# Output-projection tiles begun inside two attention stages, and input loads on one queue in order of need

## What was changed

The stick-breaking stage ends with a pair of heads written out apart: while pair 7 goes through its element-wise steps, TensorE multiplies output tiles 0 and 1 with the seven finished k-tiles, and tile 2 after the running sums; pair 7's values go to bank 0. The sliding stage puts six k-tiles of tile 0 into its chunks 5 to 7, and of tiles 1 to 3 between the last transposes. The out stage then does the missing k-tiles. The weights of those tiles are split inside the attention stage (`ahead`). Every out stage is now written out and not looped. At the start SyncE issues all of x, the first two pieces and the tables, in one order; GpSimd's loads for the modulation wait until x is there; the first two pieces' matmuls are interleaved by halves.

```diff
+    for st in plan.stages:
+        if st.kind == "out":
+            st.ahead, st.done, st.banks = {"sb": (3, (7, 7, 7, 0), (7, 6, 2, 3)), "sw": (4, (7, 7, 7, 7), (6, 1, 2, 3)),
+                                           "o0": (2, (0, 0, 0, 0), (0, 1, 2, 3)),
+                                           "o1": (2, (0, 0, 0, 0), (0, 1, 2, 3))}[st.w]
...
-            for k in range(2):
-                sp.dma_start(x[:, k, :], a["x"][:, k, :]).then_inc(x_in[k], 16)
+            first_piece(0)
+            rows(0)
+            first_piece(1)
+            rows(4)
+            sp.dma_start(kf[:, :], a["shape_table"][:, 0:N_F * P]).then_inc(const_in, 16)
+            sp.dma_start(krows, a["shape_table"][:, N_F * P:]).then_inc(const_in, 16)
...
+                if half_ == 0:
+                    pool.wait_ge(xup_done, START + KT)
...
+                    project(pe, *half(st, 0), ps[:, 0, :], act_h, act_l, ks=range(0, 4), norm=m)
                 bank_free(1)
                 project(pe, *half(st, 1), ps[:, 1, :], act_h, act_l, ks=range(0, 4))
+                if f == 0:
+                    project(pe, *half(st, 0), ps[:, 0, :], act_h, act_l, ks=range(4, 8), norm=m)
                 pe.wait_ge(const_in, 16 * 2)
                 mean(st.norm, 4)
...
-                pair(7, False)
+                out = st.following
+                scores(7)
+                pe.wait_ge(B.vl, START + 8)
+                out_part(out, 0, range(0, 7))
+                out_part(out, 1, range(0, 7))
+                running_sums(7, 0)
+                running_sums(7, 1)
+                pe.wait_ge(both[0].e2, START + 8)
+                out_part(out, 2, range(0, 4))
+                attend(7, 0, 0)
+                out_part(out, 2, range(4, 7))
+                attend(7, 1, 0).then_inc(B.pv, 1)
...
+                    if c == 5:
+                        pe.wait_ge(w.qs, base.qs + 9)
+                    if c > 4:
+                        out_part(st.following, 0, (range(0, 2), range(4, 5), range(5, 6))[c - 5])
                     if c:
                         turned(c - 1, 1)
...
+                    if c == 5:
+                        out_part(st.following, 0, range(2, 4))
...
+                pe.wait_ge(w.pe, base.pe + 8 * 7 + 4)
+                out_part(st.following, 1, range(0, 6))
                 turned(7, 0)
+                pe.wait_ge(w.pe, base.pe + 8 * 8)
+                out_part(st.following, 2, range(0, 6))
                 turned(7, 1)
+                out_part(st.following, 3, range(0, 6))
                 values(7)
+                for t in range(4):
+                    out_part(st.following, t, range(6, 7))
...
+            def out_part(st, t, ks):
+                oh, ol, ready = out_operands(st)
+                project(pe, *half(st, t), ps[:, st.banks[t], :], oh, ol, ks=ks, ready=ready)
...
+                for t in range(4):
+                    pe.wait_ge(xup_done, START + 8 * r + t - 3)
...
+                    project(pe, *half(st, t), ps[:, st.banks[t], :], oh, ol, ks=range(st.done[t], KT),
+                            ready=ready if t == 0 else None,
+                            ctx_args=(ps[:, 4 + t, 0:CTX], actc_h, actc_l) if st.ctx else None)
+                for t in range(4, 8):
...
@@ ScalarE, last pair of stick-breaking, after weights(i, 0) and weights(i, 1); VectorE likewise with split_lo
+                    else:
+                        split_hi(act, *half(st.following, 2))
                     act.wait_ge(B.pv, START + i + 1)
-                    act.activation(o_h[:, i, :], ps[:, 6, :], ACT.Copy).then_inc(B.oh, 1)
+                    act.activation(o_h[:, i, :], ps[:, 6 if nxt else 0, :], ACT.Copy).then_inc(B.oh, 1)
@@ ScalarE, out stage; VectorE likewise with split_lo
-                    if n < 6 or more(st):
+                    if n + 2 >= st.ahead and (n < 6 or more(st)):
                         split_hi(act, *half(st, n + 2))
                     if st.tail:
                         gained_hi(st.tail, n)
```

More of the change, by code:

```diff
@@ L518, in _, with first_piece, rows @@
             sp.dma_start(columns[:, :], a["columns"]).then_inc(columns_in, 16)
-            for k in range(2):
-                sp.dma_start(x[:, k, :], a["x"][:, k, :]).then_inc(x_in[k], 16)
+            def first_piece(t):
+                slot, _ = half(stages[2], t)
+                sp.dma_start(raw[:, t, :].rearrange("p (k n) -> p k n", k=KT),
+                             w_gate_up[0][0][:, :, t * D_FF:t * D_FF + P]).then_inc(landed[slot], 16)
+            def rows(first):
+                for k in range(first, first + 4):
+                    sp.dma_start(x[:, k, :], a["x"][:, k, :]).then_inc(x_in[k], 16)
+            first_piece(0)
[4 more added lines that the diff above has]
+            sp.dma_start(krows, a["shape_table"][:, N_F * P:]).then_inc(const_in, 16)
             def ring_load(st, src, t, it=0):
@@ L532, in _ @@
                     wgu, wd = w_gate_up[st.layer][st.j], w_down[st.layer][st.j]
-                    with sp.Fori(0, FT // 2) as i:
+                    if st.n["ffn"] == 0:
+                        for t in (2, 3):
+                            ring_load(st, wgu[:, :, (t % 2) * D_FF + P:(t % 2) * D_FF + 2 * P], t)
+                    with sp.Fori(1 if st.n["ffn"] == 0 else 0, FT // 2) as i:
                         for t in range(4):
@@ L731, in ffn @@
                 bank_free(0)
-                project(pe, *half(st, 0), ps[:, 0, :], act_h, act_l, norm=m)
+                if f:
+                    project(pe, *half(st, 0), ps[:, 0, :], act_h, act_l, norm=m)
+                else:
+                    project(pe, *half(st, 0), ps[:, 0, :], act_h, act_l, ks=range(0, 4), norm=m)
                 bank_free(1)
                 project(pe, *half(st, 1), ps[:, 1, :], act_h, act_l, ks=range(0, 4))
+                if f == 0:
+                    project(pe, *half(st, 0), ps[:, 0, :], act_h, act_l, ks=range(4, 8), norm=m)
                 pe.wait_ge(const_in, 16 * 2)
@@ L813, in running_sums, with attend @@
                     last.then_inc(both[e].cum, 1)
-                def attend(i, e):
+                def attend(i, e, bank=6):
                     pe.wait_ge(both[e].wl, START + i + 1)
@@ L819, in attend @@
                         vz = [t[:, j, e * P:(e + 1) * P] for t in (sbvz_l, sbvz_h)]
-                        last = three_pass(pe, ps[:, 6, j * P:], vz[0], vz[1], sw_l[e][:, off[j]:off[j] + n],
+                        last = three_pass(pe, ps[:, bank, j * P:], vz[0], vz[1], sw_l[e][:, off[j]:off[j] + n],
                                           sw_h[e][:, off[j]:off[j] + n], e == 0 and j == 0,
@@ L823, in attend, with pair @@
                     return last
-                def pair(i, nxt):
+                def pair(i):
                     scores(i)
                     pe.wait_ge(B.vl, START + i + 1)
-                    if nxt:
-                        project(pe, *loop_half(st, 0, i + 1), ps[:, 7, :], act_h, act_l)
+                    project(pe, *loop_half(st, 0, i + 1), ps[:, 7, :], act_h, act_l)
                     pe.wait_ge(B.ol, START + i)
-                    if nxt:
-                        project(pe, *loop_half(st, 1, i + 1), ps[:, 6, :], act_h, act_l)
+                    project(pe, *loop_half(st, 1, i + 1), ps[:, 6, :], act_h, act_l)
                     running_sums(i, 0)
                     running_sums(i, 1)
[L835 to L838, removed]
+                    pe.wait_ge(B.qs, START + i + 2)
+                    project(pe, *loop_half(st, 2, i + 1), ps[:, 7, :], act_h, act_l)
+                    pe.wait_ge(B.ks, START + i + 2)
                     attend(i, 0)
-                    if nxt:
-                        v_transposes(i + 1)
+                    v_transposes(i + 1)
                     attend(i, 1).then_inc(B.pv, 1)
@@ L853, in stick_breaking @@
                 with pe.Fori(0, 7) as i:
-                    pair(i, True)
-                pair(7, False)
+                    pair(i)
+                out = st.following
[10 more added lines that the diff above has]
+                attend(7, 1, 0).then_inc(B.pv, 1)
             def sliding(st):
@@ L1278, in differential, with out_operands @@
                 means(7)
+            def out_operands(st):
+                return {"sb": (o_h, o_l, (B.ol, START, 1)), "sw": (sw.o_h, sw.o_l, (S.ol, S.base.ol, 1)),
+                        "o0": (act_h, act_l, (A.fl, START, 2)), "o1": (act_h, act_l, (G.fl, G.base.fl, 1))}[st.w]
+            def out_part(st, t, ks):
+                oh, ol, ready = out_operands(st)
+                project(pe, *half(st, t), ps[:, st.banks[t], :], oh, ol, ks=ks, ready=ready)
             def out_projection(st):
                 r = st.n["res"]
[L1282 to L1291, removed]
+                oh, ol, ready = out_operands(st)
+                for t in range(4):
+                    pe.wait_ge(xup_done, START + 8 * r + t - 3)
+                    if st.ctx:
```

(28 more changed lines are left out.)

## The program it belongs to

```python
for i in range(DEPTH):                                   # first block
    x = x + 0.5 * swiglu(rms_norm(x, norm_gains[i, 0]), ffn_w_gate_up[i, 0], ffn_w_down[i, 0])
    h = rms_norm(x, norm_gains[i, 1])
    x = x + (stick_breaking_attention(h, ...) if i % 2 == 0 else sliding_window_attention(h, ...))
    x = x + 0.5 * swiglu(rms_norm(x, norm_gains[i, 2]), ffn_w_gate_up[i, 1], ffn_w_down[i, 1])

# both attentions end the same way
return o.reshape(b, s, 16 * 64) @ w_out                  # the "out" stage: 1024 -> 1024
```

## The kernel as it stood

| What | us |
|---|---|
| median of 3 runs (lowest, highest) | 2905.16 (2901.25, 2907.8) |
| the profiled execution: its own time | 2902.49 |
| the profiled execution: its span | 2900.5 |
| TensorE busy, in all (share) | 2768.1 (95%) |
| TensorE busy in 0 to 20 us | 0.00 |
| TensorE busy in 615 to 640 us, the end of stick-breaking | 12.87 of 25 |
| granted clock there, by 5 us | 0.97, 0.50, 0.50, 0.67, 1.00 |
| TensorE busy in 1525 to 1580 us, the end of the sliding stage | 35.91 of 55 |
| granted clock there, by 5 us | 1.00, 0.95, 0.71, 0.97, 0.50, 0.85, 1.00, 0.68, 0.64, 0.70, 0.62 |

### Profiler output for the unedited kernel

The page is one execution under the profiler, slowest core; times in us unless marked ns, Lnnn a source line. Parts: engine busy times, 40 slices in busy tenths (PEclk is TensorE's granted clock), DMA queues, the critical chain, the costliest instruction groups (busy, mean ns, idle before and its releaser), DMA issues.

```text
span 2900.5 us, 38451 instructions
## 1 busy us (share of the span) xinstructions
PE 2768.1 (95%) x14094; PEld 2292.2 (79%) x14094; DVE 1630.9 (56%) x2512; ACT 1137.9 (39%) x1782; POOL 155.9 (5%) x192
## 2 busy tenths in 40 slices
PE   6999999989999999999997999999999996999997
PEld 5888888878888888888776888887788885878776
DVE  4666466655666454441585544425666666467774
ACT  4322156644232142321464432213455555245443
POOL 0000000000000000000120000000010010010100
PEclk9999999999999999999998999999999997999999
DMA  5444421213444433333211333322111110111112
GB/s 152 135 131 139 145 73 51 58 44 98 137 128 142 147 102 101 91 98 101 69 37 30 97 91 101 102 89 64 45 43 35 44 36 15 59 44 30 45 30 66
DMA packets 329768, 235.22 MB, mean 81 GB/s; under 512 B 8080, under 2 KB 309264, under 8 KB 329552
## 3 DMA queue, kind: packets, MB, share of 16 engines
q1 hardware_dynamic: 320016, 203.14, 23.6%
q0 software_dynamic: 8512, 28.58, 3.4%
q10 hardware_dynamic: 1152, 2.36, 0.2%
HBM read 231.96 MB, written 2.10 MB: 81 GB/s over the span
## 4 chain that ended last, share of the span: by engine, by line
PE 89%; DVE 5%; ACT 4%; issue 1%; DMA 0%; POOL 0%; ACTq 0%; DVEq 0%; SPq 0%; POOLq 0%
PE ps L434 25%; PE ps L436 25%; PE ps L435 25%; PE ps L704 2%; PE ps L1038 2%; PE ps L1175 2%; PE ps L1013 1%; PE ps L927 1%; ACT apr L1805 1%; PE ps L806 1%; DVE tmp L483 1%; PE ps L810 1%; DVE act_l L1995 1%; PE ps L1155 1%; PE ps L1019 1%
## 5 line engine op out<-in xcount | busy, mean ns | idle before, releaser
L434 PE MATMUL ps<-act_h,wl 128*128 128x512 f32 x2224 | 891.2, 401 | 22.6 <-DVE act_l L1995 21.3
L436 PE MATMUL ps<-act_h,wh 128*128 128x512 f32 x2224 | 868.4, 390 | 0.0
L435 PE MATMUL ps<-act_l,wh 128*128 128x512 f32 x2224 | 867.1, 390 | 0.0
L429 DVE TENSOR_TENSOR wl<-raw,wh 128x1024 fp32r<-128x1024 f32 x382 | 462.8, 1227 | 406.2 <-ACT wh L425 403.4
L425 ACT ACTIVATE wh<-raw 128x1024 fp32r<-128x1024 f32 x382 | 392.8, 1050 | 425.8 <-PE ps L436 343.7
L434 PEld LDWEIGHTS ps<-act_h,wl 128*128 128x128 f32 x2224 | 418.8, 188 | 114.9 <-DVE wl L429 21.3
L435 PEld LDWEIGHTS ps<-act_l,wh 128*128 128x128 f32 x2224 | 419.0, 188 | 90.3 <-issue 7.9
L436 PEld LDWEIGHTS ps<-act_h,wh 128*128 128x128 f32 x2224 | 418.1, 188 | 89.1
L434 PE MATMUL ps<-h_h,wl 128*128 (+1 forms) x704 | 278.4, 396 | 0.0
L435 PE MATMUL ps<-h_l,wh 128*128 (+1 forms) x704 | 278.4, 396 | 0.0
L436 PE MATMUL ps<-h_h,wh 128*128 (+1 forms) x704 | 278.4, 396 | 0.0
(11 more groups left out here) (316 smaller groups left out, 3841.8 us busy)
## 6 DMA issues: line engine op xcount, KB each, us to landing
raw<-in_ffn_w_gate_up SPq DMA_DIRECT2D x176, 512.0 KB, 4.0
raw<-in_ffn_w_down SPq DMA_DIRECT2D x88, 512.0 KB, 3.7
raw<-in_a_w_in SPq DMA_DIRECT2D x32, 512.0 KB, 4.0
wmod<-in_w_mod POOLq DMA_DIRECT2D x48, 256.0 KB, 3.3
xc<-in_w_mod POOLq DMA_DIRECT2D x48, 256.0 KB, 3.2
raw<-in_sb_w_in SPq DMA_DIRECT2D x24, 512.0 KB, 3.9
raw<-in_b_w_in SPq DMA_DIRECT2D x20, 512.0 KB, 3.9
raw<-in_w_o SPq DMA_DIRECT2D x16, 512.0 KB, 3.6
```

The source lines that it names most:

```text
L429: dve.tensor_tensor(wl[:, slot, :], raw[:, slot % RAWS, :], f32(wh[:, slot, :]), ALU.subtract).then_inc(lo_done[slot], 1)
L434: pe.matmul(bank, w_lo, r_hi, start=start, stop=False, skip_group_check=skip)
L435: pe.matmul(bank, w_hi, r_lo, start=False, stop=False, skip_group_check=skip)
L436: return pe.matmul(bank, w_hi, r_hi, start=False, stop=stop, skip_group_check=skip)
```

## Timing with the edit

Change in run time: -0.2%.

The changed kernel takes 2898.86 us (median of 19 runs, 2896.14 to 2902.32), the kernel before 2903.48 us (19 runs beside them): a ratio of 0.998, 95% interval 0.9974 to 0.9986. That is 4.6 us less by the medians and 5.8 by the ratio, where the forecast had 21.5; its range went from 2875 to 2892.

What follows compares the result with a forecast made beforehand. TensorE, 95% busy, was taken to bound the kernel; gains of 7.5 us at the start, 5 in stick-breaking and 9 in sliding summed to 21.5 us, giving 2884 us, range 2875 to 2892.

Steps and rivals of the forecast that it cites:

- 7.5 from the start: Start of the kernel: loads in order of need bring the mean at about 24.5 instead of 32.98 us; 7.5 us gained.
- 5 from stick-breaking: End of stick-breaking: 63 matmuls move ahead and sums run faster, less new waits; about 5 us left.
- 9 from the sliding stage: End of sliding: 84 matmuls (19.6 us) move and value products run at full clock, less delays; about 9 us left.
- 7.2 us of squares that stay: Start: the 7.2 us from the last low part of x to the mean are squares and stay.
- 1 us off for the clock: Start: 1 us taken off the gain for a slower clock after the new wait.
- tile 2's split behind pair 7's weights: Stick-breaking: tile 2 is split only after pair 7's weights, so both value products come about 5 us later.
- tile 3's split and the last k-tile: Stick-breaking: tile 3's split waits for the first residual, the last k-tile for its output; some 4 us more.
- 14.7 us of moved matmuls: Stick-breaking: 63 matmuls move ahead, 14.7 us at 0.23 each.
- 3 us of faster sums: Stick-breaking: tiles 0 and 1 fill idle time and keep the clock up, so sums take some 3 us less.
- last transposes and values 3 to 5 us later: Sliding stage: the last transposes and values move back by 3 to 5 us.
- 5 us on tile 4: Sliding stage: tile 4's split waits for tile 0's slot and two residuals, put at 5 us.
- 2 us again over tiles 5 to 7: Sliding stage: a further 2 us lost over tiles 5 to 7.

## Review

### Why the prediction was wrong

The forecast had 21.5 us less, 2884 us: 7.5 from the start, 5 from stick-breaking and 9 from the sliding stage. Measured were 4.6 us less by the medians (2898.86 us against 2903.48) and 5.8 by the ratio (0.998, interval 0.9974 to 0.9986).

**The main cause.** All of the gain comes from the start; the output tiles begun early gave nothing, because their out stages are held by VectorE and ScalarE and by weight splits that stand too late in those engines' orders. Between the traces before and after, the start brings 10.0 us, stick-breaking 0.0, the sliding stage costs 2.0, and the late part of the kernel (from the fourth FFN stage on), with more of it at half clock, 4.3. With the start alone the kernel took a ratio of 0.9967 of the time before (0.9954 to 0.9979), 9.6 us less; with the two stages alone 1.0017 (1.0007 to 1.0027), 4.9 us more. Where the splits of tiles 2 and 3 of the stick-breaking projection were moved into earlier idle time, the changed kernel took 2891.41 us, a ratio of 0.9956 (0.994 to 0.9973); where VectorE added each residual before the next split, 2891.63 us, a ratio of 0.9965 (0.995 to 0.9979). In their traces stick-breaking then brought 8.9 us of its own by the first edit, and the sliding stage 4.9 by the second, so the order is what kept the moved matmuls from paying there. That it makes the kernel faster than the start alone (2893.28 us in the same series) isn't shown: the two are 1.9 and 1.7 us below it, their ratios overlap with its own, and their late parts took 918.0 and 918.1 us against its 912.2.

**The start: the way was right, the gain a little small.** The forecast had x split by about 17.5 us and the mean at about 24.5 by loads in order of need, with 7.2 us of squares that stay, and 1 us off for the clock. The last low part of x was done at 15.3 us and the mean came at 21.41 in place of 32.98. Two things were not in the sum: 1.14 of the 7.2 us were no squares but the split of the second weight piece, which the change moved ahead, and ScalarE's function table load (1.28 us on the chain of the kernel before) had gone ahead of the first weight piece too. The half clock behind the wait cost about 1.6 us (11.6 us at the mean, 10.0 us soon after), and alone the start is worth 9.6 us in place of 7.5.

**Stick-breaking: the waits were foreseen, their price was not.** The forecast said that tile 2's split behind pair 7's weights would cost about 5 us, tile 3's split and the last k-tile some 4 more, and that of 14.7 us of moved matmuls and 3 us of faster sums 5 would be left; these terms by themselves leave 8.7, where only the 15.0 us below were there to win, which less 9 leaves 6. The waits measured 5.34, 2.95 and 1.50 us. But two of them also lowered the clock: the 12 matmuls behind the first took 5.36 us where 2.8 would do at 0.23 each, and the 120 behind tile 3's split 29.8 where 28.0 would. TensorE lost 15.0 us around pair 7 before the change (12.1 idle in 10.11, 0.91 and 1.10, and 2.9 in sums at half clock), and 14.7 after it (10.4 idle with 0.6 at the next stage, 4.3 at half clock). The step that failed is that the new waits were priced as idle time alone: the half clock behind them, 4.3 us, stood at nothing in the sum. The idle time wasn't filled but moved. The Trainium skill, "TensorE: Matmul & The Clock Gate", section "HAM oscillation — how this bites in real kernels", tells of this pattern on waits for DMA, where the matmuls behind each wait begin at half clock; the trace agrees for the waits of 5.34 and 2.95 us on splits, with a granted clock of 0.56 in the 6 us behind the one and 0.71 in the 5.8 us behind the other; behind the wait of 1.50 us it was 1.00.

**Sliding: this is the step that failed most.** The forecast had the last transposes and values 3 to 5 us later, put 5 us on tile 4, whose split must wait for tile 0's slot, "and 2 us again over tiles 5 to 7", and kept 9 us. The last head's output came 5.3 us later in the stage, tile 4's wait was 5.24 us, and tiles 5 to 7 had none; the last value product ran at full clock as forecast (2.77 us), two before it did not (5.20 and 5.38). TensorE began its last matmul of the projection 4.6 us ahead beyond the start's 10.0. But the sum counted TensorE's time and its waits only. It took for granted that the row of residuals, VectorE's additions of the finished tiles to x, follows TensorE at 5.6 us a tile, and put that row at nothing. It doesn't follow: already before the change it ran at 6.0 us a tile from the second on, around a ring of ScalarE and VectorE work in which residual n stands behind the split for tile n + 2. With four tiles finished at once that ring still took 36 us for the last six intervals, the eighth residual began 7.6 us behind TensorE's last matmul in place of 2.8, and the next FFN stage waited 3.7 us for the low parts of x. In place of 9 us gained, the stage lost 2.0. Two rows of the trace of the kernel before, two residuals 6.0 us apart beside 24 matmuls of 0.23 us, would have shown the ring. The Trainium skill, "PSUM — Partial Sum Buffer", section "Engine vs sequencer instructions", states that the queues of ScalarE and VectorE are strict FIFO; the trace agrees, with a residual whose tile is done by 1580.54 us and that begins at 1587.16. That it is the order and not the amount of work is shown by the changed kernel with each residual put ahead of the next split: its eighth residual came 9.0 us earlier with the same instructions, 7.3 of them won within the stage. And that the order alone is worth nothing is shown by the same edit in the kernel before, at a ratio of 1.0004 (0.9993 to 1.0014).

**What stays open.** In the traces stick-breaking is at 0.0 and sliding at 2.0 us of loss, and yet the stages alone cost 4.9 us (2.0 to 7.8). In the traces the late part of the kernel falls into two groups, 912 to 913 us with 75.1 us at half clock, and 917 to 918 us with 81.9 to 85.3. The loops put back in the last two out stages changed neither the time (ratio 0.9982) nor that, and the kernel before with residuals put first, which has no late change, is in the second group, so it is not the change's code there. The clock listed for every run hints that the early tiles have a part in it: its mean over the run was 0.979 or more in 20 of 51 runs without early tiles (the kernel before, the start alone, the residuals put first in the kernel before), and in none of 48 with them. But that mean counts the half clock in the two stages as well, so how much of the 4.9 us this is, and how the early tiles would do it, stays open.

### What to carry to other kernels

Work moved into idle time of the bounding engine pays only as far as the next stage's own row of steps can start earlier and run faster; measure that row (here residual to residual, 6.0 us against 5.6 of matmul) before counting matmuls. Where weights are prepared just in time, starting tiles early takes the preparation's head start away, so the preparation has to be moved first, into the same idle time (here that took away waits of 5.3 and 3.0 us). In an engine's order, put what frees others ahead of what waits for others.

### What the runs showed of the hardware

The same late instructions took 912.8 us in one trace and 917.2 in another, with TensorE's mean granted clock at 0.96 and 0.95 and the other engines busy equally long: a difference of less than 5 us between two profiles of this kernel is no evidence on an edit. The Trainium skill, "TensorE: Matmul & The Clock Gate", section "Part 1: The HAM clock gate", says of the start of a kernel that the number of matmuls at the lower clock varies from run to run; the two groups of late stretches, with 75.1 us at half clock and with 81.9 to 85.3, would be in line with that, but no run here shows that they have that reason.

One queue delivered as much at its peak as three had. The DMA view shows up to 399 GB/s in a slice of 1.5 us ahead of 13.6 us, as long as all loads came from SyncE's queue, against up to 390 in the kernel before with the loads of ScalarE and GpSimd beside it, and the last low part of x was done at 15.3 us in place of 25.8.
